# An encoder block on eight cores: the front half's segment order rewritten

## What was changed

The list of a segment is reordered: own VA, U, V, F, then K0 T0 to K3 T3, Q, M; context V, F, VT, then K0 T0 to K3 T3, A. On DVE the root and the use of the LayerNorm statistics of an own segment now stand behind the copies of V and F. `front_sq(p + 2)` is called at the end of segment p instead of `front_sq(p + 1)` at the start. Casts are placed one by one: in own segments behind VA3, U3, K1 and Q1, in context segments behind K1. SP has each store and the load behind it at the matching place among its own DMAs, the output of A is stored last in a context segment.

```diff
--- before.py
+++ after.py
@@ -36,7 +36,9 @@
 
 WIN_SLOTS = (6, 7, 8, 9, 2, 3, 0, 1, 4, 5)
 NBG = 37
-BG_PER_SEG = 3
+
+BG_OWN = (("VA", 3), ("U", 3), ("K", 1), ("Q", 1))
+BG_CTX = (("K", 1),)
 N_ABANK = 6
 
 
@@ -47,17 +49,17 @@
     out = []
     if own:
         out += [("VA", t) for t in range(4)] + [("U", t) for t in range(4)]
+    out += [("V", t) for t in range(4)] + [("F", 0)]
+    if not own:
+        out.append(("VT", 0))
     for t in range(4):
         out.append(("K", t))
         if not last:
             out.append(("T", t))
-    if not own and p:
-        out += [("A", t) for t in range(4)]
-    out += [("V", t) for t in range(4)] + [("F", 0)]
     if own:
         out += [("Q", t) for t in range(4)] + [("M", t) for t in range(4)]
-    else:
-        out.append(("VT", 0))
+    elif p:
+        out += [("A", t) for t in range(4)]
     if last:
         out += [("A", t) for t in range(4)]
         out += [("UH", 0), ("QH", 0), ("MH", 0), ("AH", 0), ("TOT", 0), ("CUM", 0), ("REF", 0)]
@@ -417,24 +419,31 @@
                 if p == 1:
                     load_bg(0)
                     load_bg(1)
-                ring_copied(p, "K", 3)
-                sp.dma_start(out=ksc[:, :, p * SEG:(p + 1) * SEG].rearrange("h p t -> p h t"), in_=KSTG[:]).then_inc(s_kst, 16)
-                if not own and p:
-                    sp.wait_ge(s_trev, fr.tr[(p, "A", 3)] + 1)
-                    sp.dma_start(out=oasc[:, :, (i - 1) * SEG:i * SEG].rearrange("h p t -> p h t"), in_=ASTG[:]).then_inc(s_ast, 16)
+                def background():
+                    nonlocal g
+                    if p and g < NBG:
+                        store_bg(g)
+                        if g + 2 < NBG:
+                            load_bg(g + 2)
+                        g += 1
+
+                if own:
+                    background()
+                    background()
                 ring_copied(p, "V", 3)
                 sp.dma_start(out=vsc[:, :, 4 * p * VW:4 * (p + 1) * VW].rearrange("h p c -> p h c"),
                              in_=VSTG[:].rearrange("p h b c -> p h (b c)")).then_inc(s_vst, 16)
+                background()
+                ring_copied(p, "K", 3)
+                sp.dma_start(out=ksc[:, :, p * SEG:(p + 1) * SEG].rearrange("h p t -> p h t"), in_=KSTG[:]).then_inc(s_kst, 16)
                 if own:
+                    background()
                     ring_copied(p, "Q", 3)
                     sp.dma_start(out=qsc[:, :, i * SEG:(i + 1) * SEG].rearrange("h p t -> p h t"), in_=QSTG[:]).then_inc(s_qst, 16)
-                if p:
-                    for _ in range(BG_PER_SEG):
-                        if g < NBG:
-                            store_bg(g)
-                            if g + 2 < NBG:
-                                load_bg(g + 2)
-                            g += 1
+                elif p:
+                    sp.wait_ge(s_trev, fr.tr[(p, "A", 3)] + 1)
+                    sp.dma_start(out=oasc[:, :, (i - 1) * SEG:i * SEG].rearrange("h p t -> p h t"), in_=ASTG[:]).then_inc(s_ast, 16)
+            assert g == NBG
             sp.wait_ge(s_trev, fr.tr[(15, "A", 3)] + 1)
             sp.dma_start(out=oasc[:, :, 7 * SEG:8 * SEG].rearrange("h p t -> p h t"), in_=ASTG[:]).then_inc(s_ast, 16)
             sp.wait_ge(s_kst, 16 * 16)
@@ -609,18 +618,11 @@
                 if p == 0:
                     for n in (5, 7, 9):
                         convert_win(n)
-                if p < 15:
-                    front_sq(p + 1)
-                n_bg = 0
-
-                def bg():
-                    nonlocal n_bg, g
-                    if p and n_bg < BG_PER_SEG and g < NBG:
+                    front_sq(1)
+                for z, (kind, t) in enumerate(front_chunks(p)):
+                    if z and p and front_chunks(p)[z - 1] in (BG_OWN if own else BG_CTX) and g < NBG:
                         convert_bg(g)
                         g += 1
-                        n_bg += 1
-
-                for kind, t in front_chunks(p):
                     if kind in ("T", "A", "AH"):
                         m = fr.tr[(p, kind, t)]
                         if kind == "T":
@@ -662,23 +664,19 @@
                         if p and t == 0:
                             a.wait_ge(s_kst, 16 * p)
                         a.copy(out=KSTG[:, t, :], in_=bank(b)).then_inc(e, 1)
-                        if t == 3:
-                            bg()
                     elif kind == "Q":
                         a.wait_ge(s_full, n + 1)
                         if i and t == 0:
                             a.wait_ge(s_qst, 16 * i)
                         a.mul(out=QSTG[:, t, :], in_=bank(b), mul=0.125).then_inc(e, 1)
-                    elif kind == "F":
-                        bg()
                     elif kind == "TOT":
                         a.wait_ge(s_fl, 16)
                         fl = FL[:].rearrange("p h b e -> p (h b e)")
                         a.activation(out=fl, in_=fl, func=AF.Exp, scale=-1.0).then_inc(s_sp1, 1)
                         a.wait_ge(s_sp1, 1)
                         a.activation(out=fl, in_=fl, func=AF.Ln, bias=ONES[:, 0:1], scale=1.0).then_inc(s_sp2, 1)
-                while p and n_bg < BG_PER_SEG and g < NBG:
-                    bg()
+                if p + 2 < 16:
+                    front_sq(p + 2)
             a.wait_ge(s_trev, fr.tr[(15, "AH", 0)] + 1)
             a.wait_ge(s_sp2, 1)
             a.sem_inc(s_adone, 1)
@@ -906,9 +904,6 @@
                         ln_stats(VA[:, t, :], 8 * t)
                         if p < 15:
                             front_hb(p + 1, t)
-                    ln_rstd(32)
-                    for t in range(4):
-                        ln_apply(VA[:, t, :], 8 * t, VN[:, t, :], s_vn)
                 else:
                     for t in range(4):
                         front_hb(p + 1, t)
@@ -933,6 +928,10 @@
                         if p == 15:
                             v.wait_ge(e, n // N_ABANK + 1)
                             v.sem_inc(s_fl, 16)
+                        if own:
+                            ln_rstd(32)
+                            for tt in range(4):
+                                ln_apply(VA[:, tt, :], 8 * tt, VN[:, tt, :], s_vn)
                     elif kind == "VT":
                         gelu_done(p, "VT", 0)
                         ln_stats(VAT[:, :], 0)
```

## The computation

```python
h = rms_norm(x, norm_mix_g)
z = h @ w_in                       # u_a, v_a (512 each), q, k, v (512 each), 8 forget logits
out_a = gelu(u_a) * (W_s LN(gelu(v_a)) + b)      # 128-position blocks, 8 heads of 64
out_b = softmax(q k^T / 8 + c[t] - c[s], s <= t) v   # c = cumsum(log sigmoid(forget logits))
x = x + concat(out_a, out_b) @ w_out
x = x + (silu(conv(up)_g) * conv(up)_val) @ w_down   # up = rms_norm(x) @ w_up, causal conv of width 3
out = rms_norm(x, norm_final_g)
```

## Where the time went without the edit

| | us |
|---|---|
| median of 3 runs | 3206.65 (3205.63 to 3212.82) |
| profiled execution, its own time | 3210.66 |
| its span on the slowest core (core 5) | 3209.1 |
| spans of the eight cores | 3167.6 to 3209.1 |
| front half of core 5 (to the first bias of the halo part) | 889.7 |
| halo part | 91.2 |
| attention and feed-forward | 2228.2 |

### Its profile

One profiled execution on the slowest core, in us unless ns is written; L12 is line 12 of the kernel. 1 busy time (PEld: TensorE's weight loads), 2 busy tenths in 40 slices (PEclk: granted clock), 3 DMA queues, 4 the chain that ended last, 5 costly groups with the idle time before them and its releaser, 6 DMA issues.

```text
span 3209.1 us, 66440 instructions; the slowest of 8 cores (3167.6 to 3209.1 us)
## 1 busy us (share of the span) xinstructions
PE 2534.0 (79%) x21326; PEld 1136.5 (35%) x21326; DVE 1946.9 (61%) x3452; ACT 1813.7 (57%) x2350; POOL 528.7 (16%) x644
## 2 busy tenths in 40 slices
PE   0666586657837878898898998889989989988866
PEld 0323232323424333333343343334333333433322
DVE  2534554456423677359738936973993796398485
ACT  2333344343205766677776777767777777766221
POOL 0000000000002222223222322322332232222010
PEclk9878787788857899999999999999999999999999
DMA  7363636443173332234325323431532443152230
GB/s 211 112 202 120 188 128 197 160 162 112 47 276 130 102 116 90 79 96 138 108 61 164 108 82 101 145 104 47 169 101 85 115 138 100 50 169 87 64 101 33
DMA packets 233837, 384.93 MB, mean 120 GB/s; under 512 B 18704, under 2 KB 181008, under 8 KB 230304
## 3 DMA queue, kind: packets, MB, share of 16 engines
q1 hardware_dynamic: 233504, 380.69, 37.2%
HBM read 319.15 MB, written 61.47 MB: 119 GB/s over the span
## 4 chain that ended last, share of the span: by engine, by line
PE 38%; DVE 31%; issue 15%; ACT 6%; DMA 5%; SPq 2%; DVEq 2%; ACTq 0%; PEldq 0%
PE PS L1511 9%; DVE Y L1132 7%; DVE Y L1128 7%; PE PS L1418 6%; PE PS L1398 6%; PE PS L1244 4%; PE PS L1459 4%; PE PS L1249 3%; DVE Y L1082 3%; PE PS L1501 3%; DMA WST<-w_up 2%; DVE VP L1029 2%; DVE ACTT L1085 2%; ACT DUMP L571 2%; ACT AG L766 1%
## 5 line engine op out<-in xcount | busy, mean ns | idle before, releaser
L790 ACT ACTIVATE PT<-PS 128x1024 bf16<-128x1024 f32 (+3 forms) x1152 | 1113.1, 995 | 310.5 <-PE PS L1398 256.9
L1501 PE MATMUL PS<-HT,WR 128*128 128x512 bf16 x2816 | 773.4, 394 | 154.7 <-ACT AG L766 106.0
L1188 POOL TENSOR_TENSOR VP<-VR,WG 128x520 bf16<-128x520 bf16 x288 | 382.7, 1329 | 1586.0 <-ACT WG L703 981.9
L1418 PE MATMUL PS<-VP,PT 128*128 128x65 bf16 x8832 | 485.6, 197 | 11.3 <-DVE OB L1047 10.5
L1398 PE MATMUL PS<-QR,KR 64*128 64x512 bf16 (+2 forms) x2304 | 452.6, 389 | 51.6 <-ACT PT L790 49.8
L1418 PEld LDWEIGHTS PS<-VP,PT 128*128 128x128 bf16 x8832 | 352.1, 99 | 257.7 <-issue 255.4
L766 ACT COPY AG<-PS 128x512 f32<-128x512 f32 x352 | 206.9, 594 | 338.7 <-DVE Y L1082 320.5
L1501 PEld LDWEIGHTS PS<-HT,WR 128*128 128x128 bf16 x2816 | 233.9, 100 | 376.8 <-issue 234.6
L1511 PE MATMUL PS<-WD,ACTT 128*128 128x512 bf16 x1408 | 351.3, 378 | 4.8 <-DVE ACTT L1085 4.8
L1206 POOL COPY AG<-AHALO 128x2 f32<-128x2 f32 x352 | 155.1, 456 | 1039.5 <-DVE Y L1082 744.7
L1128 DVE TENSOR_SCALAR Y<-AG,WC,BC 128x512 f32<-128x512 f32 x352 | 284.1, 807 | 54.5 <-ACT AG L766 45.6
(11 more groups left out here) (155 smaller groups left out, 1949.9 us busy)
## 6 DMA issues: line engine op xcount, KB each, us to landing
WR<-wusc SPq DMA_DIRECT2D x176, 512.0 KB, 3.6
VR<-vsc SPq DMA_DIRECT2D x288, 130.0 KB, 2.5
KR<-ksc SPq DMA_DIRECT2D x288, 128.0 KB, 2.2
XA<-x SPq DMA_DIRECT2D x15, 2048.0 KB, 11.5
WST<-w_up SPq DMA_DIRECT2D x44, 512.0 KB, 7.5
WR<-wosc SPq DMA_DIRECT2D x16, 1024.0 KB, 4.9
X<-x SPq DMA_DIRECT2D x8, 2048.0 KB, 9.0
out<-X SPq DMA_DIRECT2D x32, 512.0 KB, 5.1
```

The source lines that it names most:

```text
L790: a.activation(out=PT[s % NPT][:, :, d * 128:512], in_=sc[:, :, d * 128:512], func=AF.Exp).then_inc(s_exp, 1)
L1188: p.tensor_tensor(out=VP[1][n % NPR][:, :].rearrange("p (b c) -> p b c", b=8), in0=VR[n % NVR][:, :].rearrange("p (b c) -> p b c", b=8), i ...
L1418: r = pe.matmul(PSUM[:, o:o + 65], lhsT=PT[s % NPT][:, e, q * 128:(q + 1) * 128], rhs=VP[q // 2][n % NPR][:, (kb % 4) * VW + 65 * e:(kb % ...
L1501: r = pe.matmul(b, lhsT=WR[:, q % 4, k * 256 + y * 128:k * 256 + (y + 1) * 128], rhs=HT[:, k, :], start=(k == 0), stop=(k == 7))
```

## Expected

A chain across engines, with waits for HBA and weight loads, bounds the front half. 121.1 + 7 x 73.7 - 5.6 = 631.4, plus 67.9 ends it at 699.3, 190.4 less: 3210.7 becomes 3020.3 us, range 3000 to 3070.

## Measured

The edit saved 5.5% of the run time.

The changed kernel is **faster**. The profiled execution took 3033.89 us against 3210.66 before and 3020 forecast; the ratio is 0.9454, with a 95% interval of 0.9440 to 0.9469. The median over all six runs, 3051.43 us (3030.86 to 3145.73), lies above the profiled one because three of the six show a whole die at a lower clock; the other three took 3030.86, 3033.89 and 3034.74.

What follows compares the result with a forecast made beforehand.

Steps and rivals of the forecast that it cites:

- last segment: Final front-half segment, without HBA: PE reaches M at 38.5 instead of 39.6, gain 1.1 us, 67.9 us in all.
- halo part: Part after the front half: 91.2 us untouched, with 0 to 15 us more if all cores reach it together.
- Squares: ACT at segment boundaries: the edit leaves the squares where they were, 4.8 us at every boundary, gaining and costing nothing.
- Loads: Weight loads ahead of ACT's casts: at least 20 us from load to cast, slowest landing 16.5, so all these waits go.
- The chain of a pair: Own plus context segment: squares, root, HBA and V0's copy, then K fills, gating and A, 73.7 us a pair.
- PE's arrival at K1: Own segments: 13 fills, one at half clock, F and T0 take about 27 us, so PE waits 1 to 2 us.
- K1's full clock: First K1 fill of own segments taken at full clock behind a wait of about 2 us; nearest row 1.89 us.
- both low: Clock bound: K1 of own and K0 of context segments both at half clock behind their waits, 3033 us in all.
- Rival 1: Front half: the new order of V and K buys nothing, a pair stays at 79.2 us, time 3059; chance 0.2.
- ahead of M: DVE, own segments: LayerNorm root and use, some 9 us, done by 40 before M at 42.3; moving them costs nothing.
- Rival 2: Front half: everything overlaps better, clock high throughout, last A copies hidden by 2 us a pair, 2994 us; chance 0.11.
- Rival 3: ACT mid-segment: late loads stop casts with copies behind them; slower than before, 3370 us at 30 us landing; chance 0.02.

Runs made afterwards that it cites:

- Experiment 3: Changed kernel with the four squares of segment p + 2 on ACT ahead of the copy of K0 instead of at segment end; 2990.72 us profiled.
- Experiment 1: Kernel before with its old fill order, but casts one by one, each store and load right behind; 3084.24 us profiled, ratio 0.9633.
- experiment 8: Changed kernel with the stores and loads of own segments' first two casts issued behind the store of V; 3096.49 and 3097.43 us.
- experiment 5: Changed kernel with DVE's copies of V placed between the HBA blocks instead of behind them; 2954.43 us profiled, median 2953.41, ratio 0.9207.
- experiment 2: Changed kernel's fill order and LayerNorm root place, but casts and loads in threes as before; 3179.23 us, ratio 0.9901.
- experiment 4: Changed kernel with the LayerNorm root and its use back ahead of the copies of V and F on DVE; 3098.87 and 3098.89 us.
- experiment 7: Experiment 5 with x of even segments loaded earlier and both sets of squares at the end of own segments; median 2952.99 us, ratio 0.9188.
- experiment 6: Changed kernel with the edits of experiments 3 and 5 together; 2970.99 us profiled, ratio 0.9286.

## Review

### Why the prediction was right, and where a step missed

The total was 13.6 us too low: 3033.9 against 3020.3 for the profiled execution. By parts, forecast against measured:

| | forecast | measured | difference |
|---|---|---|---|
| PE's start of own segment 1 | 115.5 | 114.1 | -1.4 |
| seven pairs | 515.9 | 530.6 | +14.7 |
| last segment | 67.9 | 64.7 | -3.2 |
| halo part | 91.2 | 94.6 | +3.4 |
| rest | 2228.2 | 2228.4 | +0.2 |

*Squares.* As the order showed, they did not move: 4.8 us still stand at each boundary (263.02 to 267.80). Experiment 3 shows what moving them gives, 43 us.

*Loads.* As forecast: no wait beyond segment 1. Experiment 1 shows that this is the larger part, experiment 8 what one misplaced pair of calls costs.

*The chain of a pair.* K1 of own segment 5 starts 28.6 us after PE's start (forecast 28.6), K0 of segment 6 at 60.6 (58.7), and K0 to the end of A3 is 14.9 (15.0). Of the 1.9 us at K0, 1.4 had come in before M, behind the slow fill of K1; DVE's part of the chain was right to half a microsecond. **The step that missed is PE's arrival at K1, "about 27, so it waits 1 to 2 us", and with it K1's full clock.** I had put one of PE's 13 fills at half clock (1.8), F at 2 and a fill at 1.77; no half-clock fill came, 12 fills and F together took 21.66 us (1.73 for each fill leaves 0.9 for F), and PE was there at 23.9. The early arrival costs nothing by itself, as K1 starts when DVE lets it. But the wait was 4.70 us, and the fill behind it took 3.57 us instead of 1.89. The seven pairs hold the test in themselves. The fills VA to V and F of own segments 3 and 5, then the windows of three pairs on core 2:

```profile
188.57 23.28 PE L1243 MATMUL PS<-WIN,HTA 128*128 128x512 bf16 x126
262.29 21.66 PE L1243 MATMUL PS<-WIN,HTA 128*128 128x512 bf16 x126
```

```profile
189.15:263.02 73.87, 62.33 (x405) 31.22 (x410) 50.33 (x125) 39.21 (x57) 0.00 (x0) 0.91 0.75 214
263.02:338.34 75.32, 62.03 (x403) 31.07 (x409) 50.32 (x125) 39.09 (x57) 0.00 (x0) 0.93 0.72 202
...
415.16:492.88 77.72, 71.12 (x401) 33.73 (x407) 50.32 (x125) 39.48 (x57) 0.00 (x0) 0.78 0.71 202
```

In the first, the one own segment whose K1 ran at full clock (216.99, 1.89 us, after 2.95 us of wait), the pair took 73.87 us, where 73.7 was forecast. Its fills took 23.28 us, 1.6 more than those of segment 5: that is what one fill at half clock costs, as in the forecast; PE reached K1 later, and the wait stayed nearer to the forecast's. The second, with K1 at 1.2 GHz, took 75.32. That is 1.5 us, about the 1.7 of the fill. The Trainium skill (TensorE: Matmul & The Clock Gate, section HAM oscillation) has bursts parted by waits start at half clock each; this trace agrees in eleven of the twelve waits for V copies on core 2 and differs in that one after 2.95 us. On all eight cores the eleven K1 fills of own segments behind waits of 2.8 to 3.4 us took 1.89 us each, and of those behind about 4 us or more none did. The length of the wait is not all that decides, as the fills behind the 2.3 to 2.6 us of experiment 5 show, four at full clock and three at half.

*What I had no term for.* The third pair, 77.72 us, is PE under a lower clock while it never rests: own segment 9 is busy 44.72 of 45.21 us at a granted 0.81. Its K1 has no wait, and the pair is some 2.5 us above the 75.2 of other pairs. From PE's start to PE's start the seven pairs stand 0.8, 0.0, 1.6, 3.1, 4.0, 3.7 and 1.5 us above the forecast 73.7, 14.7 in all. The first, third and seventh have the slow K1 alone, 3.9 us. The fourth to sixth, 10.8 us, have the lower clock. On core 0, without it, these three take 75.1 to 75.2 us, so an estimate from that core gives 4.3 of the 10.8 to the slow K1 and 6.5 to the lower clock. The profiled 3033.9 lies next to the bound of "both low", 3033, but only in part for its reason.

*The last segment.* PE reached M after 35.3 us instead of 38.5, which is the whole -3.2: the half-clock fill did not come (1.8), and the fills and F had been counted a little long. *The halo part* took 3.4 of the 0 to 15 us that I had left it. On all eight cores it went from 87.5 to 91.5 us on average, while the cores came to reach it 13.4 us apart instead of 32.4. The experiments fit that: experiment 2, with the new order of fills but the cores 24.4 us apart, has 88.7, the seven others, 6 to 19 us apart, 91.2 to 93.5. That the closer arrival is the cause is likely; no run changes it alone.

*The rivals.* Rival 1, that V then K buys nothing, fell: with timely loads it buys 50 us. But experiment 4 shows how near it was. Its price rested on DVE, and without the move of the root, which I had costed at nothing because it lay "ahead of M", the change would have been at 3099. The step's number held, but the weight of that edit was in the cover it gives K1, which the prediction used and did not name. Rival 2 fell: eleven of the twelve fills behind a wait ran at half clock, and the copies of A still hold PE up at each context segment's end. Rival 3 did not come up, as no cast waited beyond segment 1; experiment 8 brings its mechanism about by placing the loads late, at a cost of 63 us.

**A better version.** Experiments 5 and 7 beat both kernels: 2953 us, 8% under the kernel before, with DVE emptying V banks between the blocks of HBA. Experiment 5 is the simpler.

### What to carry to other kernels

Where one engine casts or consumes streamed tiles, look at where the load's issue stands in the in-order queue of the issuing engine before judging the transfer: the same 7.7 us of landing cost 126 us when issued at the end of a segment and nothing two casts ahead. When banks of a shared ring are filled in another order, ask which engine empties them and what it does first; V copies behind 22 us of DVE work cost PE a wait in nearly every segment, and the same copies put in between were worth 79 us. And a wait has two prices, its length and the clock of what follows, so that cutting it from 6.4 to 2.6 us gave back 3.8 us each time and, in four segments of seven, 1.7 of fill as well. Work moved to an idle stretch must also have its data there: squares that were ready to start 7 to 8 us behind the issue of their load waited for it (experiments 3 and 6).

### What the runs showed of the hardware

For part of the front half cores 2 and 3 ran at a clock that is neither of TensorE's two levels. Windows at 400 to 440 us of the changed kernel, core 0 and then core 2:

```profile
400.00:440.00 40.00, 36.36 (x224) 18.08 (x222) 24.41 (x69) 23.78 (x33) 0.00 (x0) 0.94 0.73 211
```

```profile
400.00:440.00 40.00, 38.14 (x187) 17.75 (x189) 23.93 (x67) 22.50 (x31) 0.00 (x0) 0.79 0.72 201
```

The four fills of Q in own segment 9 took, on core 0 and on core 2:

```profile
451.13 7.07 PE L1248 MATMUL PS<-HTA,WIN 128*128 128x512 bf16 x32
```

```profile
451.20 8.57 PE L1248 MATMUL PS<-HTA,WIN 128*128 128x512 bf16 x32
```

7.07 over 8.57 is 0.82, between the two levels of 1.2 and 2.4 GHz. Core 3 shows it with core 2 (0.79 in the same stretch), cores 0 and 1 of the same die do not (0.94 and 0.96), nor do the four of the other. The Trainium skill (TensorE: Matmul & The Clock Gate, section Seeing it yourself) tells of a peak-current limit at 13/16 of the clock, which the 0.82 fits; it has it take a whole die, and by this trace the lower clock held for two of its four cores. Core 2 was the slowest core by it: its span is 3032.4 us, and that of the slowest core outside the pair, core 7, 3026.8.

On the slowest core the loads of x landed in 10.9, 13.7 and 14.4 us (shortest, median, longest, from segment 1 on) against 8.5, 11.2 and 12.2 before, while the weights' median stayed near 7.6. More traffic alone does not explain it: experiment 3 moved 218 GB/s in these segments where the change moved 201, and its median on its slowest core was 11.9; over all cores the medians lie at 11.2 to 12.9 us before, 12.0 to 13.7 in the change and 11.9 to 12.9 in experiment 3.
